# Border columns of a norm ahead of its other columns, in the pooling layer of a four-layer diffusion backbone

### Which function is being tuned?

```
def pool_mixer(x, w, scale):                     # layer 2's mixer
    ...                                          # S: running sum of x along the tokens
    for g, win in enumerate((2, 4, 8, 16)):      # 256 channels each
        lo, hi = clip(t - win // 2, 0, T), clip(t + win - win // 2, 0, T)
        pooled.append((S[hi] - S[lo]) / (hi - lo))
    d = concatenate(pooled, -1) - x
    y = einsum('btgc,gcd->btgd', d.reshape(bsz, T, 4, 256), w)
    return y.reshape(bsz, T, 1024) * scale

for i in range(4):                               # mixers: LRU, short conv, pooling, LRU
    mod = silu(cond) @ w_mod[i] + b_mod[i]       # 6 x 1024 numbers
    sh1, sc1, g1, sh2, sc2, g2 = split(mod, 6)
    h = x * (1 + sc1) + sh1
    x = layer_norm(ALPHA * x + g1 * mixer_i(h), ln_g[i, 0], ln_b[i, 0])
    h = x * (1 + sc2) + sh2
    f = square(relu(h @ mlp_w1[i] + mlp_b1[i])) @ mlp_w2[i] + mlp_b2[i]
    x = layer_norm(ALPHA * x + g2 * f, ln_g[i, 1], ln_b[i, 1])
```

### Which lines change?

Norm 3 of half 0 is no longer run to its end before the border: after the statistics the 8 last columns of half 0 are subtracted and scaled on their own for all tiles at once (`XEND`), ScalarE makes the border columns from them with gain, bias and modulation folded into one step, and the other 1016 columns are normalised beside the out products and ScalarE's last step of that norm beside `up`. `up` of layer 2's half 1 takes 12 modulation tiles in place of 17, and 5 go to `down` of half 0, after which the numbers derived from them are formed. The first sweep of `TAIL_AT` starts one slot later. ScalarE's affine of norm 4 of half 1 moves from units 1 to 8 of `up` to units 18 to 25.

```
@@ -350,6 +350,7 @@
     HPA = [f32(POOL_LO + i * 16 * PW, 4 * PW) for i in range(2)]
     PAA, PBA = f32(POOL_LO + 32 * PW, 4 * PW), f32(POOL_LO + 48 * PW, 4 * PW)
     HE, PAE, PBE = (f32(POOL_LO + 64 * PW + i * 768, 8 * 24) for i in range(3))
+    XEND = f32(X_LO, C * T).rearrange("p (c t) -> p c t", t=T)[:, :, HT - 8:HT]
     HALL, XALL = b16(H_LO, C * T).rearrange("p (c t) -> p c t", t=T), f32(H_LO, C * HT).rearrange("p (c t) -> p c t", t=HT)
 
     HALVES = [(1, 0)] * 3 + [(0,)]
@@ -358,11 +359,11 @@
 
     MOD_AT = {}
     _w1 = [k for k in range(1, 26) if k % 3]
-    _w3 = [4, 7, 10, 13] + list(range(15, 28))
+    _w3 = [5, 8, 11, 14, 16, 18, 20, 21, 23, 24, 26, 27]
     for _l in range(1, DEPTH):
         _n = 0
         for _ph, _slots in ((('w1', 1), range(8, 25) if _l == 1 else _w1 if _l == 2 else _w3), (('w2', 1), [k // 2 for k in range(14)]),
-                            (('w1', 0), _w1)):
+                            (('w1', 0), _w1), (('w2', 0), range(5) if _l == 3 else ())):
             for _i, _s in enumerate(_slots):
                 MOD_AT.setdefault((_l, *_ph, _s), []).append((_n, _i % 2 if _ph[0] == 'w1' else 0))
                 _n += 1
@@ -376,7 +377,7 @@
 
     for _c in range(3):
         for _d, _w in ((0, 'rec'), (1, 'conv'), (3, 'copy'), (4, 'gate'), (5, 'drive'), (6, 'decay'), (7, 'root'), (8, 'scan')):
-            _tail('w1', 13 + 5 * _c + _d, (_w, _c))
+            _tail('w1', (14, 18, 23)[_c] + _d, (_w, _c))
     _tail('w1', 28, ('rec', 3))
     _tail('w1', 29, ('conv', 3))
     _tail('w1', 31, ('copy', 3), ('rec', 4))
@@ -846,6 +847,7 @@
                 e.activation(out=HID[j], in_=PS[bank['up', l, h, j]], func=AF.Relu,
                              bias=V('b1', l * 32 + j)).then_inc(*relu.up((l, h, j)))
                 if (l, h) == (2, 1) and j < 16 and j % 2 == 0:
+                    steps(first_x, 1)
                     pool_first(j // 2)
                 if j in (1, 2) and fresh is not None:
                     steps(fresh, 1)
@@ -857,7 +859,7 @@
                         steps(fresh, 2)
                     for step in TAIL_AT.get(('w1', j), ()):
                         tail_step(*step)
-                if (18 <= j <= 25 if l == 0 else 1 <= j <= 8) and rest is not None:
+                if (18 <= j <= 25 if l == 0 or (l, h) == (2, 1) else 1 <= j <= 8) and rest is not None:
                     steps(rest, 1)
                 if j >= 10 and fresh is not None and (h == 1 or l == 1) and not (l == 0 and 18 <= j <= 25):
                     steps(fresh, 1)
@@ -905,14 +907,14 @@
             if what in ('rec', 'copy', 'gate', 'decay', 'root'):
                 {'rec': rec_out, 'copy': conv_copy, 'gate': gate_tanh, 'decay': decays, 'root': roots}[what](1, c)
 
-        def mlp(l, norms):
+        def mlp(l, norms, first_x):
             if l == DEPTH - 1:
                 steps(norms[0], 10)
                 up(l, 0, norms[0], None)
                 down(7, 0)
                 run_out(norm(7, 0))
                 return None
-            up(l, 1, norms[0], norms[1])
+            up(l, 1, norms[0], norms[1], first_x if l == 2 else None)
             run_out(norms[0])
             if l == 2:
                 norms[1] = norm(4, 0)
@@ -1039,11 +1041,12 @@
                 e.wait_ge(*hx.at((3, 1, c)))
                 e.activation(out=he[:, c, 8:24], in_=X[c][:, HT:HT + 16], func=AF.Identity, bias=modcol(2, 0, c),
                              scale=der(2, 'op1', c))
-            run_out(side)
+            steps(side, 2)
+            e.wait_ge(*derv.at(('B', 1)))
+            e.wait_ge(*xn.at(('end', 1)))
             for c in range(C):
-                e.wait_ge(*hx.at((3, 0, c)))
-                ins = e.activation(out=he[:, c, 0:8], in_=X[c][:, HT - 8:HT], func=AF.Identity, bias=modcol(2, 0, c),
-                                   scale=der(2, 'op1', c))
+                ins = e.activation(out=he[:, c, 0:8], in_=X[c][:, HT - 8:HT], func=AF.Identity, bias=der(1, 'gb2', c),
+                                   scale=der(1, 'ga2', c))
             ins.then_inc(*hpool.up('border'))
 
         def pool_first(c):
@@ -1184,6 +1187,12 @@
             e.tensor_tensor(out=der(l, 'tmp', 0, 8), in0=B, in1=op1n, op=ALU.mult).then_inc(*derv.up(('b0', l)))
             e.wait_ge(*derv.at(('b0', l)))
             e.tensor_tensor(out=der(l, 'gb2', 0, 8), in0=der(l, 'tmp', 0, 8), in1=sh1n, op=ALU.add).then_inc(*derv.up(('B', l)))
+
+        def derive_rest(l):
+            mod_sum(l, 16, 48)
+            derive_branch(l)
+            derive_h(l)
+            derive_x(l)
 
         def z_add(ln, h, mo):
 
@@ -1223,18 +1232,19 @@
             e.tensor_scalar(out=RSTD, in0=RSTD, scalar1=0.0, scalar2=LN_EPS / ALPHA ** 2, op0=ALU.max,
                             op1=ALU.add).then_inc(*var.up((ln, h, 1)))
             yield
+            n = HT - 8 if (ln, h) == (3, 0) else HT
             for c in range(C):
-                xa = X[c][:, half(h)]
+                xa = X[c][:, h * HT:h * HT + n]
                 e.wait_ge(*zsq.at((ln, h, c)))
                 if summed(ln, h):
                     e.wait_ge(*acc.at((ln, h, 7, 's')))
-                e.tensor_tensor(out=xa, in0=xa, in1=MEAN, op=ALU.subtract).then_inc(*xn.up((ln, h, c, 0)))
+                e.tensor_tensor(out=xa, in0=xa, in1=MEAN[:, 0:n], op=ALU.subtract).then_inc(*xn.up((ln, h, c, 0)))
                 yield
             e.wait_ge(*rstd.at((ln, h)))
             for c in range(C):
-                xa = X[c][:, half(h)]
+                xa = X[c][:, h * HT:h * HT + n]
                 e.wait_ge(*xn.at((ln, h, c, 0)))
-                e.tensor_tensor(out=xa, in0=xa, in1=RSTD, op=ALU.mult).then_inc(*xn.up((ln, h, c)))
+                e.tensor_tensor(out=xa, in0=xa, in1=RSTD[:, 0:n], op=ALU.mult).then_inc(*xn.up((ln, h, c)))
                 yield
 
         def z_sum(ln, h, mo):
@@ -1246,11 +1256,13 @@
             for _ in range(n):
                 next(part, None)
 
-        def out_proj(l):
+        def out_proj(l, side):
             ln, norms = 2 * l, []
             for h in (1,) if l == 2 else HALVES[l]:
                 for mo in range(C):
                     z_add(ln, h, mo)
+                    if l == 2:
+                        steps(side, (1, 1, 1, 1, 1, 2, 2, 3)[mo])
                     if l == 0 and h == 1:
                         for n in (24 + 2 * mo, 25 + 2 * mo):
                             four_tile(n)
@@ -1331,15 +1343,12 @@
             run_out(norms[1])
             mod_sum(l + 1, 0, 16)
             derive_op1(l + 1)
-            if norm_h(2 * l + 1):
-                derive_second(l)
+            derive_second(l)
             side = norm(2 * l + 1, 1)
             up(l, 0, side)
             run_out(side)
-            mod_sum(l + 1, 16, 48)
-            derive_branch(l + 1)
-            derive_h(l + 1)
-            derive_x(l + 1)
+            if l < 2:
+                derive_rest(l + 1)
             for mo in range(C):
                 z_sum(2 * l + 1, 0, mo)
                 if l == 1:
@@ -1348,6 +1357,9 @@
                 if l == 2:
                     for step in TAIL_AT.get(('w2', mo), ()):
                         tail_step(*step)
+                    mods_in(3, ('w2', 0, mo))
+            if l == 2:
+                derive_rest(3)
             return norm(2 * l + 1, 0)
 
         def taps(q, c, ks):
@@ -1635,9 +1647,20 @@
             e.scalar_tensor_tensor(out=segs(H[c][:, HT + b * 512:HT + b * 512 + 512], 256), in0=s3[:, :, 8:264], scalar=1.0 / w,
                                    in1=h3[:, :, 8:264], op0=ALU.mult, op1=ALU.subtract).then_inc(*pooled.up(('b', c, b)))
 
-        def pool_border():
+        def pool_border(side):
 
             step = Steps('border')
+            steps(side, 1)
+            for c in range(C):
+                e.wait_ge(*zsq.at((3, 0, c)))
+            e.tensor_tensor(out=XEND, in0=XEND, in1=MEAN[:, HT - 8:HT].unsqueeze(1).broadcast_to([P, C, 8]),
+                            op=ALU.subtract).then_inc(*xn.up(('end', 0)))
+            steps(side, 2)
+            e.wait_ge(*rstd.at((3, 0)))
+            e.wait_ge(*xn.at(('end', 0)))
+            e.tensor_tensor(out=XEND, in0=XEND, in1=RSTD[:, HT - 8:HT].unsqueeze(1).broadcast_to([P, C, 8]),
+                            op=ALU.mult).then_inc(*xn.up(('end', 1)))
+            steps(side, 2)
             he, n = segs(HE, 24), 8 * 24
             e.wait_ge(*hpool.at('border'))
             e.tensor_scalar(out=he[:, :, 0:8], in0=he[:, :, 0:8], scalar1=m_ap, scalar2=None, op0=ALU.mult).then_inc(*step())
@@ -1847,7 +1869,7 @@
             e.wait_ge(*modp.at((0, 4 * k - 5)))
             four_mods(k)
         for l in range(DEPTH - 1):
-            for ph in (('w1', 1), ('w2', 1), ('w1', 0)):
+            for ph in (('w1', 1), ('w2', 1), ('w1', 0), ('w2', 0)):
                 prev = {}
                 if ph == ('w1', 1):
                     e.wait_ge(*z.at((2 * l, 1, 7)))
...
```

(13 more changed lines are left out.)

### What did one profiled run look like?

How to read it: one execution, slowest core, us unless ns; L and a number is a source line. 1 busy time by engine, 2 the same in 40 slices (tenths; PEclk the granted TensorE clock), 3 DMA queues, 4 the chain that set the end, 5 groups by cost and what they waited for, 6 DMA issues and landing times.

```text
span 2804.3 us, 28387 instructions; the slowest of 8 cores (2781.4 to 2804.3 us)
## 1 busy us (share of the span) xinstructions
PE 2248.6 (80%) x10092; PEld 986.4 (35%) x10092; DVE 1689.7 (60%) x2049; ACT 1298.9 (46%) x1184; POOL 81.7 (3%) x152
## 2 busy tenths in 40 slices
PE   0555529999999999999999956988899934457995
PEld 0122214444444444444444422433344411123442
DVE  5699977634642576563466656857766668744124
ACT  1688866350322432553044236412655558855302
POOL 0000000000000000000000000000000000000000
PEclk9877769999999999999999978999999977778997
DMA  9520076666654232165665321556574311022441
GB/s 275 197 38 1 15 187 168 134 150 150 157 137 76 45 69 52 35 153 131 151 165 127 69 43 40 130 147 132 134 151 81 67 30 30 19 44 51 79 79 63
DMA packets 60778, 280.26 MB, mean 100 GB/s; under 512 B 13792, under 2 KB 13920, under 8 KB 39904
## 3 DMA queue, kind: packets, MB, share of 16 engines
q0 software_dynamic: 28480, 147.37, 29.6%
q1 hardware_dynamic: 32160, 131.09, 13.8%
HBM read 413.14 MB, written 12.65 MB: 152 GB/s over the span
## 4 chain that ended last, share of the span: by engine, by line
PE 58%; ACT 11%; DVE 10%; issue 10%; DMA 8%; SPq 2%; DVEq 0%; ACTq 0%; POOLq 0%
PE ps L517 57%; DMA arena<-wmodT 6%; ACT arena L800 2%; DVE arena L1231 2%; DVE arena L1115 1%; DMA arena<-xT 1%; PE ps L529 1%; ACT arena L812 1%; DVE arena L1198 1%; DVE arena L1367 1%; ACT arena L980 1%; SPq L1805 1%; ACT arena L994 1%; ACT arena L997 1%; DVE arena L1237 1%
## 5 line engine op out<-in xcount | busy, mean ns | idle before, releaser
L517 PE MATMUL ps<-arena 128*128 128x512 bf16 x9760 | 2192.1, 386 | 489.3 <-ACT arena L954 229.1
L517 PEld LDWEIGHTS ps<-arena 128*128 128x128 bf16 x9760 | 960.3, 99 | 1712.9 <-issue 615.4
L846 ACT ACTIVATE arena<-ps,arena 128x1024 bf16<-128x1024 f32 x224 | 247.5, 1110 | 307.9 <-PE ps L517 266.2
L1115 DVE SCALAR_TENSOR_TENSOR arena<-arena 128x1024 f32<-128x1024 f32 x192 | 232.5, 1220 | 238.1 <-DMA arena<-wmodT 238.1
L768 ACT ACTIVATE arena<-arena 128x1024 bf16<-128x1024 f32 x112 | 117.4, 1049 | 525.3 <-DVE arena L1198 525.3
L1198 DVE SCALAR_TENSOR_TENSOR arena<-ps,arena 128x1024 f32<-128x1024 f32 x112 | 143.5, 1282 | 328.5 <-PE ps L517 327.9
L1270 DVE TENSOR_TENSOR arena<-arena 128x1024 bf16<-128x1024 bf16 x224 | 152.8, 689 | 245.2 <-ACT arena L846 244.6
L1367 DVE SCALAR_TENSOR_TENSOR arena<-arena 128x1024 f32<-128x1024 f32 (+1 forms) x96 | 157.4, 1640 | 10.3
L767 ACT ACTIVATE arena<-arena 128x1024 bf16<-128x1024 f32 x56 | 59.0, 1054 | 188.8 <-DVE arena L1198 188.8
L800 ACT ACTIVATE arena<-arena 128x1024 bf16<-128x1024 f32 x88 | 103.9, 1231 | 91.7 <-DVE arena L1237 91.7
L1798 POOL DMA_DIRECT2D arena<-wstream x136 | 72.1, 531 | 2513.5 <-PE ps L517 2480.6
(11 more groups left out here) (149 smaller groups left out, 1037.3 us busy)
## 6 DMA issues: line engine op xcount, KB each, us to landing
arena<-wstream POOLq DMA_DIRECT2D x136, 1024.0 KB, 9.2
arena<-wmodT SPq DMA_DIRECT2D x148, 512.0 KB, 5.4
arena<-wmodT SPq DMA_DIRECT2D x11, 2048.0 KB, 19.3
arena<-xT SPq DMA_DIRECT2D x8, 1024.0 KB, 28.2
xsp<-arena SPq DMA_DIRECT2D x8, 1024.0 KB, 27.3
arena<-xsp SPq DMA_DIRECT2D x8, 1024.0 KB, 11.8
yT<-arena SPq DMA_DIRECT2D x8, 512.0 KB, 3.2
arena<-wgates POOLq DMA_DIRECT2D x2, 1024.0 KB, 12.2
```

The lines of the kernel that those rows point to most:

```text
L517: ins = e.matmul(PS[p][:, b], lhsT=ws[i], rhs=xs[i][:, b], start=(i == 0), stop=(i == n - 1))
L846: e.activation(out=HID[j], in_=PS[bank['up', l, h, j]], func=AF.Relu, bias=V('b1', l * 32 + j)).then_inc(*relu.up((l, h, j)))
L1115: e.scalar_tensor_tensor(out=wm, in0=wm, scalar=1.0, in1=SB, op0=ALU.mult, op1=ALU.mult, accum_out=MODL[l][:, n:n + 1]).then_inc(*modp.up( ...
```

### How long did it take before?

| | |
|---|---|
| time, median of 3 runs | 2802.12 us |
| the profiled execution | 2805.88 us, its span 2804.3 us on the slowest core |
| TensorE busy | 2248.6 us (80% of the span), mean granted clock 0.915 |
| VectorE, ScalarE busy | 1689.7 us (60%), 1298.9 us (46%) |
| DMA | 280 MB in packets, 100 GB/s |
| the chain that ended last | TensorE 58%, ScalarE 11%, VectorE 10%, issue 10%, DMA 8% |

### What was predicted before the run?

It took a chain, not an engine's throughput, to bound the kernel. 16.8 - 3 + 8 = about 22 us off 2802.1 gave 2780 us, range 2768 to 2795.

### What happened to the run time?

The kernel now needs 0.86% less time.

The kernel after takes 2775.44 us (median of 4 runs, 2775.0 to 2790.06), 0.9914 of the kernel before, with a 95% interval of 0.9888 to 0.994. That ratio is some 24 us less, a change of under 2%; the medians themselves, 2802.12 and 2775.44 us, are 26.7 us apart. Where a die's cores ran at a lower granted clock, the run is left out of the ratios and only the other die is read from the trace.

A forecast was written before the change was run, and what follows sets the result against it.

The forecast's parts named there:

- The first term: Ahead of layer 2's out products: TensorE restarts at 1655.3 instead of 1672.1, 16.8 us gained.
- The charge of 3 us: Beside the out products: the other twelve sweeps, 13.7 us, mostly hide in VectorE's idle time; 3 us charged.
- The second gain: End of the first product: nearly all of TensorE's 9.8 us wait for squares behind modulation tiles goes, 8 us gained.
- The step that failed: Second half's down product: five moved tiles and the sweep's later slot meet a TensorE busy throughout; nothing charged.
- The 9.5 us wait for streamed weights: TensorE's wait for streamed weights, said to possibly move either way; no size given to the move.
- The strongest way to the other side: ScalarE's moved affine and VectorE's first-half filter delay squares, weight wait doubles: some 32 us given back, ending at 2812 us.

### Why was the prediction right?

The forecast was 2780 us, some 22 us less than before, as the sum of three terms; 2775.44 us was measured, 0.9914 of the kernel before. The main cause is that VectorE's long sweeps through a norm left the chain that TensorE waited for: with the border columns first, but the modulation tiles and the sweep's slot as before, the kernel took 0.9941 of the time of the kernel before, and TensorE's wait ahead of the out products fell from 29.3 to 12.4 us.

- The first term, 16.8 us for a restart after two narrow operations and four sweeps instead of sixteen sweeps and ScalarE's affine, came out at 16.9 us (29.3 to 12.4 us of wait, on the median core). It could be read from rows, because every operation that stayed in the chain had a duration there. With the border columns computed apart but all sixteen sweeps still ahead of the filter, the wait was 25.55 us: the twelve sweeps are 13.1 us of the gain, and ScalarE's affine, which no longer stands between them and the border, is the other 3.8 us.
- The charge of 3 us for the sweeps in their new place came out at 2.0 us. It is what the stretch from the first out product to the first MLP product grew by, and it was gone with all sweeps run ahead of the border. The 13.7 us of work beside the out products found VectorE idle between additions and ahead of the next norm.
- The second gain, 8 us for fewer modulation tiles in the first product, came out at 9.1 us on the median core, in the stretch from that product to the end of the next wait for a norm's statistics. With the tiles alone moved that stretch fell from 207.8 to 198.5 us. The mechanism was the one named, squares queued behind tiles, and the runs showed why they queued: with five of the 17 loads left out and all 17 multiplications kept, the stretch fell to 199.6 us. On the slowest core VectorE stood idle 30.6 us for loads of tiles, and the squares that came behind those tiles in its program waited with it.
- That second term was near for a partly wrong reason. It was sized by the waits of the slowest core, 9.8 us; on the median core they were only 6.6 us. The rest is TensorE's clock, which the prediction did not count: from the first product to the wait for statistics the matmuls' busy time fell from 193.4 to 190.4 us on the median core, and the granted clock, 0.95 to 0.97 there on the eight cores before, was 0.98 to 0.99 after. The last section shows it for the profiled cores.
- The step that failed is the one that charged nothing for the five tiles in the down product of half 0 (the half taken second) and for the later sweep, because TensorE was busy throughout there. A busy engine has no slack for a late neighbour: with the tiles alone moved, the part from the end of that wait for statistics to layer 3 took 2.3 us more, as TensorE waited three times 0.85 us for an addition that VectorE took behind a tile. The sweep's later slot gave some 2 us back, since one more product runs while the sweep's weights load. With the slot put back in the full change this part took 341.4 us, with the later slot 339.3 us, and in the kernel before 339.7 us. The 9.5 us wait for streamed weights, which the prediction left open, was this one: it fell to between 0.5 and 3.2 us. Cost and gain cancel, which is luck, so the sum did not show the mistake.
- The strongest way to the other side, ScalarE's moved affine and VectorE's filter holding up the squares, did not come: between the first product and the next norm's statistics there is no wait above 0.6 us on the profiled core.

### What carries over to other kernels?

When an operation needs only a few columns of a long pass, compute those columns apart, ahead of the pass, and let the rest run where the engine idles between other work; the gain is the part of the pass that leaves the chain, and the charge is what the new place cannot hide. Where an engine works through its program in order, as VectorE did here, everything behind the use of a load waits for that load, so a stream of loads should be spread to the rate at which they land, or go where nothing urgent follows. In a stretch where one engine is always busy, ask of each added operation whose result that engine is about to need.

### What did the runs show of the hardware?

The short waits cost more here than their length. In the kernel before, TensorE waited five times for squares at the end of the first MLP product of half 1, 9.8 us in all on the slowest core; in the kernel after it did not. The busy time and granted clock of the first product and the start of the second, of the kernel before (core 3) and then after (core 5); the columns are the stretch, its length, the busy time and instructions of TensorE's matmuls, its weight loads, VectorE, ScalarE and GpSimd, the clock, the DMA share and rate. The row of TensorE's timeline ahead of the waits and two shorter stretches inside them, of the kernel before, come first:

```profile
1724.14 118.00 PE L517 MATMUL ps<-arena 128*128 128x512 bf16 x546 [0.54 <-ACT arena L800]
...
1842.20:1844.00 1.80, 0.00 (x0) 0.00 (x0) 0.16 (x1) 0.00 (x0) 0.00 (x0) 1.00 0.88 332
1845.87:1858.00 12.13, 6.00 (x13) 1.16 (x14) 8.87 (x15) 2.12 (x2) 0.00 (x0) 0.50 0.41 135
```

```profile
1716.20:1842.20 126.00, 124.34 (x560) 54.27 (x560) 88.07 (x138) 58.86 (x53) 4.23 (x8) 0.98 0.51 112
1842.20:1860.00 17.80, 8.04 (x21) 2.12 (x22) 11.54 (x19) 2.12 (x2) 0.28 (x1) 0.62 0.44 154
...
1716.20:1922.20 206.00, 194.58 (x868) 84.38 (x868) 148.51 (x206) 75.78 (x69) 7.18 (x14) 0.95 0.53 124
```

```profile
1826.00:1893.40 67.40, 67.35 (x313) 30.34 (x310) 49.56 (x50) 14.81 (x14) 3.01 (x6) 1.00 0.58 132
1700.80:1893.40 192.60, 190.43 (x868) 84.33 (x868) 142.77 (x196) 84.54 (x77) 7.24 (x14) 0.99 0.53 120
```

The same 868 matmuls took 206.0 us before and 192.6 us after. Of the 13.4 us, 9.3 us are idle time, most of it the five waits. TensorE's busy time fell as well, by 194.58 - 190.43 = 4.2 us: the engine had run for 118 us without a pause; the granted clock was still 1.00 (2.4 GHz) at the start of the first wait and then 0.50 (1.2 GHz) through the other waits and the matmuls between them, 0.62 over the 17.8 us. In the kernel after it was 1.00 there. At the full level a matmul of 512 columns took 118.00 / 546 = 0.216 us in the kernel before. The Trainium skill, "TensorE: Matmul & The Clock Gate", section "Wait — 56ns, not 53.3ns?", gives 215.7 ns from start to start at 2.4 GHz and 426.7 ns at 1.2 GHz; the trace agrees with both: right behind the last wait, at a granted clock of 0.50, six matmuls in a row start 0.427 us apart, the first at 1856.39 and the last at 1858.52 us of the kernel before.

VectorE's narrow operations are cheap but not free: in the kernel after 64 columns took 0.22 us (L1656) and 16 columns 0.17 us (L1688), against 1.22 us for 1024 columns (L1230). The border's chain after the statistics, two such operations, ScalarE's eight copies of 0.3 us each and the filter, therefore takes only 7.4 us, from 1647.40 to TensorE's restart at 1654.78, and four of the sweeps fit under it almost without cost.
